# Streaming encoder step: spread activation sums, another order of loads and stores, and split sample products in the feed-forward stage

## The edit

VectorE's five sums of an iteration are spread: one goes into the iteration's second unit, two ahead of the first additions of the next iteration's first unit, two behind them. One difference gets a place of its own (block 7) instead of overwriting a block. The copy of the sample's columns goes from VectorE to ScalarE (`keep_sample`). Stores are split into a first pair (blocks 0 and 7) and a second pair (2 to 6), and the loads of activation steps 4 and 5 and two pieces of w_down go ahead of the last stores, while a third piece goes behind them. In the down stage evictions of a product are spread over steps 0, 2, 3 and 4 of the next one instead of two each in steps 0 and 1; the sample's 88 matmuls are split into three pieces behind the fourth, fifth and sixth product; the sample's closing work moves from the sixth to the seventh product; the seventh product runs four last steps row tile by row tile instead of three; the residual loads come in another order; and in the closing chain a row tile is scaled after the next one's eviction.

```diff
-BLK_A, BLK_S = slice(0, 4), slice(4, 7)
 PRODUCTS = ((5, ("22",), None), (0, ("12", "22"), ALU.subtract), (6, ("11",), None), (3, ("21", "11"), ALU.subtract),
-            (4, ("11", "22"), ALU.add), (2, ("21", "22"), ALU.add), (1, ("11", "12"), ALU.add))
+            (4, ("11", "22"), ALU.add), (2, ("21", "22"), ALU.add), (7, ("11", "12"), ALU.add))
 ACT_EVICTS = (2, 1, 1, 0, 0, 0, 0)
 DVE_EVICTS = (0, 1, 1, 2, 2, 1, 1)
 STEPS = len(PRODUCTS) * FH
-TOGETHER = FH - 3
+TOGETHER = (FH - 3,) * 6 + (FH - 4,)
+EVICT_AT = (0, 2, 3, 4)
+SAMPLE_AT = {3: range(0, 4), 4: range(4, 8), 5: range(8, FH)}
+ROW_AT = (6 * FH + 7, 6 * FH + 8, 6 * FH + 9, 6 * FH + 10)
+ORDER = (0, NBLK, 1, 2, 3, 4, 5, 6, 7)
...
-ORDER = (NBLK, 0, 1, 2, 3, 4, 5, 6, 7)
...
-SQUARES = [(i, 1) for i in range(4)] + [(i, 0) for i in range(4, 8)] + [(NBLK, 0), (NBLK, 1)] + \
-          [(i, 0) for i in range(4)] + [(i, 1) for i in range(4, 8)]
+SQUARES = [(i, 1) for i in range(4)] + [(i, 0) for i in range(4, 8)] + [(0, 0), (NBLK, 0), (NBLK, 1)] + \
+          [(i, 0) for i in range(1, 4)] + [(i, 1) for i in range(4, 8)]
...
-    def store_pair(it):
-        sp.wait_ge(s_made, it * 6 + 6)
+    def put(it, blk, rows, src, stored):
+        dst = act_dram[blk:blk + rows, bass.ds(it, 1), :, :].rearrange("b o p n -> (o p) b n")
+        sp.dma_start(dst, src).then_inc(stored, 16)
+    def store_first(it):
+        sp.wait_ge(s_made, it * 5 + 1)
         sp.sem_inc(passed, 1)
-        for blk, src, stored in ((BLK_A, x_whole[1][:, 0:4, TH:TH + HALF], a_stored),
-                                 (BLK_S, x_whole[1][:, 4:7, 0:HALF], s_stored)):
-            dst = act_dram[blk, bass.ds(it, 1), :, :].rearrange("b o p n -> (o p) b n")
-            sp.dma_start(dst, src).then_inc(stored, 16)
+        put(it, 0, 1, x_whole[1][:, 0:1, TH:TH + HALF], a_stored)
+        put(it, 7, 1, x_whole[1][:, 7:8, 0:HALF], a_stored)
+    def store_second(it):
+        sp.wait_ge(s_made, it * 5 + 5)
+        sp.sem_inc(passed, 1)
+        put(it, 2, 2, x_whole[1][:, 2:4, TH:TH + HALF], s_stored)
+        put(it, 4, 3, x_whole[1][:, 4:7, 0:HALF], s_stored)
...
-        sp.wait_ge(a_stored, 16 * (f + 1))
-        sp.wait_ge(s_stored, 16 * (f + 1))
+        sp.wait_ge(*((a_stored, 32 * (f + 1)) if blk in (0, 7) else (s_stored, 32 * (f + 1))))
...
-    store_pair(0)
+    store_first(0)
     reload(0, 1)
+    store_second(0)
     with sp.Fori(1, NIT - 2) as it:
         reload(it, 0)
-        store_pair(it)
+        store_first(it)
         reload(it, 1)
+        store_second(it)
     reload(NIT - 2, 0)
-    store_pair(NIT - 2)
+    store_first(NIT - 2)
+    store_second(NIT - 2)
+    store_first(NIT - 1)
     load_weights(0)
     for q in range(4):
         load_act(q)
-    for n in range(1, 4):
+    for n in range(1, 3):
         load_weights(n)
-    store_pair(NIT - 1)
-    for q in range(4, STEPS):
+    for q in range(4, 6):
         load_act(q)
-        if q % 2 and 4 + (q - 5) // 2 < len(CHUNKS):
-            load_weights(4 + (q - 5) // 2)
+    store_second(NIT - 1)
+    for q in range(6, STEPS):
+        load_act(q)
+        if q % 2 and 3 + (q - 7) // 2 < len(CHUNKS):
+            load_weights(3 + (q - 7) // 2)
         if q == 10:
-            sp.wait_ge(a_stored, 16 * NIT)
+            sp.wait_ge(a_stored, 32 * NIT)
+            sp.wait_ge(s_stored, 32 * NIT)
             for half in range(2):
                 sp.dma_start(post(half), norm_ffn_post[0:1, half * HALF:(half + 1) * HALF].to_broadcast([P, HALF])
                              ).then_inc(gains_loaded, 16)
...
             sp.wait_ge(g_done, UNIT * FT)
             for o in range(3):
                 load_x1(o)
-        if q == 5 * FH + 9:
-            store_y(0)
-            load_x1(3)
-    for o in range(1, NT):
+        if q in ROW_AT:
+            store_y(ROW_AT.index(q))
+            load_x1(ROW_AT.index(q) + 3)
+    for o in range(len(ROW_AT), NT):
         store_y(o)
         if o + 3 < NT:
             load_x1(o + 3)
-    for n in range(3):
-        sp.wait_ge(y_stored[n], 16 * sum(2 if NRT <= ORDER[o] < NBLK else 1 for o in range(n, NT, 3)))
+    sp.wait_ge(y_stored, 16 * (NT + NRT))
...
+    def keep_sample(it, e):
+        act.wait_ge(a_step, unit(it, e) * 10 + 10)
+        act.activation(s_act[:, e, bass.ds(it, 1), :].rearrange("p o (h s) -> p (o h) s", h=2),
+                       x_whole[1][:, 2 * e:2 * e + 2, TH + HALF:TOKENS], ACT.Copy).then_inc(s_kept, 1)
     def step(it, e, ahead, head=True):
         nxt = (it, 1) if e == 0 else (it + 1, 0)
         if head:
             copy_v(it, e)
             w_round(it, e, 6)
+        keep_sample(*((it, 0) if e else (it - 1, 1)))
...
-        if p and f < 2:
-            evict(p - 1, 2 * f)
-            evict(p - 1, 2 * f + 1)
+        if q == 4:
+            keep_sample(NIT - 1, 1)
+        if p and f in EVICT_AT:
+            evict(p - 1, EVICT_AT.index(f))
         if p == 2 and 3 <= f < 7:
             square(f - 3, 1)
         if p == 4 and 3 <= f < 7:
             square(f + 1, 0)
-        if p == 5 and f == 2:
+        if p == 6 and f in (1, 4, 5, 6):
+            square((1, 4, 5, 6).index(f), 0)
+        if p == 6 and f == 2:
+            root(0)
             sample_out()
-        if p == 5 and f in (3, 4):
-            square(NBLK, f - 3)
-        if p == 5 and f == 5:
+        if p == 6 and f == 3:
+            square(NBLK, 0)
+            square(NBLK, 1)
+        if p == 6 and f == 4:
             root(NBLK)
-        if p == 6 and f in (1, 3, 5, 7):
-            square(f // 2, 0)
-        if p == 6 and f in (2, 4, 6, 8):
-            root(f // 2 - 1)
+        if p == 6 and f in (5, 6, 7):
+            root(f - 4)
...
-    def sample():
+    def sample(fs):
         for n in range(len(CHUNKS) - 3, len(CHUNKS)):
             w_landed(pe, n)
-        pe.wait_ge(s_made, 6 * NIT)
+        pe.wait_ge(s_kept, 2 * NIT)
         pe.wait_ge(a_step, 10 * (FT - 1) + 6)
-        for f in range(FH):
+        for f in fs:
             for j in range(4):
                 last = pe.matmul(SBANK[j * DEC:(j + 1) * DEC, :], s_act[:, j % 2, f, :], w_piece(f"{j % 2 + 1}{j // 2 + 1}", f),
                                  start=(f == 0), stop=(f == FH - 1))
-        last.then_inc(y_done, 1)
+        if fs[-1] == FH - 1:
+            last.then_inc(y_done, 1)
...
-        for f in range(TOGETHER):
+        for f in range(TOGETHER[p]):
             for r in range(NRT):
                 down(p * FH + f, r)
         for r in range(NRT):
-            for f in range(TOGETHER, FH):
+            for f in range(TOGETHER[p], FH):
                 down(p * FH + f, r)
-        if p == 4:
-            sample()
+        if p in SAMPLE_AT:
+            sample(SAMPLE_AT[p])
...
-            dve.wait_ge(a_stored, it * 16)
+            dve.wait_ge(s_kept, it * 2 - 1 + e)
+            dve.wait_ge(*((s_stored, it * 32) if e else (a_stored, it * 32)))
...
-    def sums(it):
+    def act_sum(it, dst, a, b, op):
+        act_of = x_whole[1][:, 0:4, TH:TH + HALF]
+        out = act_of[:, 2, :] if dst == 2 else x_whole[1][:, dst, 0:HALF]
+        dve.tensor_tensor(out, act_of[:, a, :], act_of[:, b, :], op).then_inc(s_made, 1)
+    def first_sum(it):
+        dve.wait_ge(a_step, unit(it, 0) * 10 + 10)
+        if not isinstance(it, int) or it:
+            dve.wait_ge(a_stored, it * 32)
+        act_sum(it, 7, 1, 0, ALU.subtract)
+    def two_sums(it):
         dve.wait_ge(a_step, unit(it, 1) * 10 + 10)
         if not isinstance(it, int) or it:
-            dve.wait_ge(s_stored, it * 16)
-        act_of = x_whole[1][:, 0:4, TH:TH + HALF]
-        for dst, a, b in ((4, 0, 3), (5, 0, 2), (6, 1, 3)):
-            dve.tensor_tensor(x_whole[1][:, dst, 0:HALF], act_of[:, a, :], act_of[:, b, :], ALU.add).then_inc(s_made, 1)
-        for dst, b in ((1, 0), (2, 3)):
-            dve.tensor_tensor(act_of[:, dst, :], act_of[:, dst, :], act_of[:, b, :], ALU.subtract).then_inc(s_made, 1)
-        dve.tensor_copy(s_act[:, :, bass.ds(it, 1), :].rearrange("p e o (h s) -> p (e o) h s", h=2),
-                        x_whole[1][:, 0:4, TH + HALF:TOKENS].rearrange("p (e h) s -> p e h s", h=2)).then_inc(s_made, 1)
+            dve.wait_ge(s_stored, it * 32)
+        act_sum(it, 4, 0, 3, ALU.add)
+        act_sum(it, 5, 0, 2, ALU.add)
+    def last_sums(it):
+        act_sum(it, 6, 1, 3, ALU.add)
+        act_sum(it, 2, 2, 3, ALU.subtract)
     def step(it, e, last=False):
-        for m in (1, 2):
-            for c in range(2):
-                v_add(it, e, c, m)
+        if e:
+            first_sum(it)
+        else:
+            two_sums(it - 1)
+        for c in range(2):
+            v_add(it, e, c, 1)
+        if not e:
+            last_sums(it - 1)
+        for c in range(2):
+            v_add(it, e, c, 2)
         for c in range(2):
             silu_2(it, e, c)
         if last:
...
                 act_low(q)
                 low(q)
         finish(it, e)
-        if e == 1:
-            sums(it)
+        if last:
```

(52 more changed lines are left out.)

## The program it belongs to

```
def rms_norm(x, g):
    y = x * lax.rsqrt(jnp.mean(x * x, axis=-1, keepdims=True) + EPS)
    return y * g

def swiglu(h, w_gate_up, w_down):
    gate, up = jnp.split(h @ w_gate_up, 2, axis=-1)
    return (jax.nn.silu(gate) * up) @ w_down

xp = xp + rms_norm(mix, norm_mix_post[l])
xp = xp + rms_norm(swiglu(rms_norm(xp, norm_ffn_pre[l]), w_gate_up[l], w_down[l]), norm_ffn_post[l])
```

## Where the time went without the edit

| what | value |
|---|---|
| measured time, median of 3 runs | 1561.56 us (1560.32 to 1561.59) |
| the profiled execution's own time | 1562.47 us |
| its span in the trace | 1560.7 us |
| TensorE matmuls busy | 1483.7 us, 95% of the span |
| VectorE busy | 963.6 us, 62% |
| ScalarE busy | 701.6 us, 45% |
| GpSimd busy | 582.3 us, 37% |
| mean granted TensorE clock | 0.988 |

### One profiled run, no edit

One profiled execution on the slowest core, in us unless ns is written; L12 is line 12 of the kernel. 1 busy time (PEld: TensorE's weight loads), 2 busy tenths in 40 slices (PEclk: granted clock), 3 DMA queues, 4 the chain that ended last, 5 costly groups with the idle time before them and its releaser, 6 DMA issues. The chain is left out here.

```text
span 1560.7 us, 28530 instructions
## 1 busy us (share of the span) xinstructions
PE 1483.7 (95%) x10202; PEld 1370.8 (88%) x10202; DVE 963.6 (62%) x1522; ACT 701.6 (45%) x1570; POOL 582.3 (37%) x407
## 2 busy tenths in 40 slices
PE   6999999999999999999997899999999999999996
PEld 5899999989899998997787899999999998788674
DVE  6574473655836457645458555666666565667888
ACT  6354364564745547534335333333333332554353
POOL 2201102002020111442211877777777781414441
PEclk9999999999999999999998999999999999999999
DMA  6112112121121220545221133333323325932225
GB/s 196 49 51 72 53 42 70 52 69 56 37 68 55 65 78 20 177 152 181 71 82 58 51 102 101 101 101 101 97 78 101 92 83 205 339 95 85 84 91 203
DMA packets 153616, 150.68 MB, mean 97 GB/s; under 512 B 15960, under 2 KB 118656, under 8 KB 153536
## 3 DMA queue, kind: packets, MB, share of 16 engines
q1 hardware_dynamic: 146624, 140.96, 29.1%
q10 hardware_dynamic: 6912, 8.65, 1.6%
HBM read 107.60 MB, written 41.99 MB: 96 GB/s over the span
## 5 line engine op out<-in xcount | busy, mean ns | idle before, releaser
L2089 PE MATMUL m_ya<-f_xc,w_hi 128*128 128x264 f32 x704 | 145.6, 289 | 16.1 <-DVE f_temps L2337 12.2
L902 POOL TENSOR_TENSOR w_lo<-w_raw,w_hi 128x1024 fp32r<-128x1024 f32 x19 | 46.2, 2440 | 278.5 <-ACT w_hi L930 278.5
L1821 ACT ACTIVATE w_hi<-w_raw 128x512 fp32r<-128x512 f32 x88 | 55.6, 633 | 205.8 <-POOL w_raw L1741 205.8
L2089 PE MATMUL m_yb<-f_xc,w_hi 128*128 128x264 f32 x704 | 144.1, 285 | 0.8 <-DVE f_xc L2251 0.8
L1746 POOL TENSOR_TENSOR w_lo<-w_raw,w_hi 128x512 fp32r<-128x512 f32 x88 | 122.8, 1405 | 36.9 <-ACT w_hi L1821 36.9
L2089 PEld LDWEIGHTS m_ya<-f_xc,w_hi 128*128 128x128 f32 x704 | 116.1, 191 | 18.5 <-DVE f_temps L2337 12.8
L2089 PEld LDWEIGHTS m_yb<-f_xc,w_hi 128*128 128x128 f32 x704 | 116.2, 190 | 1.0 <-DVE f_xc L2251 1.0
L1229 DVE TENSOR_TENSOR_SCAN b_fail<-b_fail 128x128 f32<-128x128 f32 (+8 forms) x72 | 93.2, 1294 | 38.7 <-ACT b_fail L958 38.6
L2114 PE MATMUL m_ya<-x_hi 128*128 128x512 f32 x396 | 109.3, 397 | 1.3 <-DVE x_hi L2396 1.3
L1805 POOL TENSOR_TENSOR x_whole<-f_wd_rest 128x512 f32<-128x512 f32 x43 | 66.5, 1550 | 104.7 <-DVE x_hi L2396 104.7
L329 POOL TENSOR_TENSOR w_lo<-w_raw,w_hi 128x1024 fp32r<-128x1024 f32 x15 | 36.2, 2412 | 181.0 <-ACT w_hi L365 180.9
(11 more groups left out here) (334 smaller groups left out, 4679.5 us busy)
## 6 DMA issues: line engine op xcount, KB each, us to landing
f_raw<-act_scratch SPq DMA_DIRECT2D x77, 256.0 KB, 2.7
w_raw<-in_w_in_dram SPq DMA_DIRECT2D x32, 512.0 KB, 3.9
f_raw<-in_w_gate_up_dram SPq DMA_DIRECT2D x22, 512.0 KB, 8.1
f_raw_odd<-in_w_gate_up_dram SPq DMA_DIRECT2D x22, 512.0 KB, 4.4
act_scratch<-x_whole SPq DMA_DIRECT2D x11, 1024.0 KB, 4.3
m_gate<-gate_scratch SPq DMA_DIRECT2D x16, 528.0 KB, 4.2
act_scratch<-x_whole SPq DMA_DIRECT2D x11, 768.0 KB, 6.9
f_wd_rest<-in_w_down_dram SPq DMA_DIRECT2D x7, 1024.0 KB, 8.7
```

Source lines behind the costliest of these rows:

```text
L902: pool.tensor_tensor(w_lo[:, SLOT[j % NU], :, :], w_raw[:, 1, SLOT[j % NU], :, :], w_hi[:, SLOT[j % NU], :, :].bitcast(F32), ALU.subtract) ...
L1821: act.activation(w_flat(m, 0), whole, ACT.Copy).then_inc(w_rounded, 1)
L2089: last = pe.matmul(BANK[m][c][:, 0:CH], w_slot(m, w)[:, k, :], left(m, x, k, c), start=(m < 3 and k == 0 and n == 0), stop=(k == 3 and n = ...
```

## Forecast, written ahead of the run

TensorE was taken to bound both changed stages, with its idle time and the tail to be won: 13.5 + 6.5 + 2 - 1 + 1.5 = 22.5 us, so 1539 us, 8 times in 10 between 1531 and 1552 us.

## Measured

Faster: a run takes 1.3% less time than it did.

The changed kernel takes 1539.71 us, the median of four runs (1539.11 to 1540.54), against 1560.94 us before: a ratio of 0.9867 with a 95% interval of 0.985 to 0.9884, so it is faster by 1.3%. The profiled execution took 1540.54 us and has a span of 1538.7 us. All times here are of executions in the chip's fast state; one execution, of the kernel with the sums and the copy put back on VectorE, fell in its slow state (1812.92 us at a granted clock of 0.752) and is left out.

The account below looks back on a forecast made before the run.

Parts of the forecast that it names:

- Gate-and-up: Gate-and-up stage: three sums, about 5 us, leave the path of an addition 1.4 us late; 13.5 us gained over 10 iterations.
- Start of the down stage: First down product: two steps loaded ahead cover most of a 6.0 us wait and slow matmuls; 6.5 of about 7.5 us.
- Seams between the products: Down products: wider evictions and the sample pieces at the seams hide about 2 us.
- Seventh product: Last down product: VectorE also gets the sample's closing work and four late steps must be ready sooner; loss of 1 us.
- Tail: Behind the last matmul: the last eviction starts 4.7 us late; scaling one row tile later overlaps the chain, gaining 1.5 us.
- The way to the other side: Moved sums make a later product wait, the sixth load leaves the gap, VectorE costs the last product 5 us: 1566 us.

## Looking back

### Why the prediction was right, and which terms were off

The forecast was 1539 us, a saving of 22.5 us; the kernel takes 1539.71 us, 21.2 us less than before (1560.94), and the span of its trace shrank by 22.0 us. The main cause of the gain is in the gate-and-up stage: once an iteration, TensorE waited 1.4 us for an addition on VectorE that stood behind five sums and a copy of the sample's columns. The stage went from 485.8 to 471.3 us in the traces, 14.5 of the 22.0 us. With the sums in one block and the copy behind them on VectorE again, the stage took 485.1 us and the kernel 1552.65 us: 13.8 of the 14.5 us came back, and the other 0.7 us stay open.

**Gate-and-up, forecast 13.5 us, measured 14.5.** The place and the size were right: a wait of 1.4 us can give back no more than itself. What the prediction named as the lever, three sums of 1.7 us each leaving the path, was enough but not needed. Moving the copy to ScalarE is enough too: with all five sums in one block and only the copy moved, the stage took 471.7 us and the kernel 1541.35 us; with the sums spread and the copy on VectorE, 470.6 us and 1538.87 us. The prediction looked at the large pieces of the block and did not ask which small piece alone nearly equalled the lateness: the copy, 1.2 us of 1.4. The 0.2 us that should be left per iteration did not show as a wait.

**Start of the down stage, forecast 6.5 us, measured 7.2.** The place was right: activation loads stood behind the last stores, and the gap also left the next matmuls slow (2.93 us for six, where six later take 1.39). With the last stores alone put back ahead of the loads, the first product took 36.5 us against 31.3 (31.2 to 31.3 in every run that kept the new order), so the order gives 5.2 us. The other 2 us were not settled; the piece of w_down that is loaded later is a candidate that was not tried alone.

**Seams between the products, forecast 2 us, measured 1.2.** The later evictions and the pieces of the sample's products were to hide 2 us. TensorE's waits for VectorE there fell from 2.1 to 1.7 us; no run tried these edits alone.

**Seventh product, forecast a loss of 1 us, measured a loss of 5.3.** This is the term that failed, by its size; its direction was right. The prediction gave two reasons: the sample's closing work now falls into this product, and four late steps, done row tile by row tile, have to be ready sooner. The late steps weigh: with three instead of four, the product took 36.0 us instead of 39.8. The closing work hardly does: with it back in the sixth product the seventh took 38.6 us, within the 38.4 to 39.9 us of the runs that leave this product alone, and 0.7 us less of waiting.

TensorE goes through a step of one row tile in 0.7 us, a step of four in 2.8 us, and VectorE had the step after the eighth ready only at 1517.3, 1.8 us after TensorE could have used it. Then the granted clock, a term that the prediction did not have, fell to 0.50 for 4 us, after 12 us in which TensorE was busy for 7.19 us; with three late steps it stayed at 1.00. The waits in this product grew by 2.8 us (4.5 to 7.3), and the slow matmuls behind them cost about as much: 21 of them took 7.7 us from start to start, where at full clock they take 4.9. In all six traces with the wait of 1.77 us the next nine matmuls were slow (3.66 to 4.21 us); in the one without it they took 2.25.

Two more waits, of 1.40 and 1.37 us, stood in every version with the new order of scaling, and for them there was a third reason that the prediction did not name. A scaling and a weighing of a finished row tile now fall into one step, so VectorE's rests come 4.4 us apart where TensorE needs 2.8 us for a step; before, the two alternated, and the rests came 3.0 and 3.8 us apart. The scalings themselves are no slower than before (two in 2.47 us, before 2.46). This is read from the timelines; no run put the old order back.

**Tail, forecast 1.5 us, measured 3.7.** Scaling a row tile after the next one's eviction was to give 1.5 us. The fourth late step helps there too, which the prediction left out: the row tiles end 2.8 us apart, VectorE's chain for one fits into that, and the last eviction starts at the last matmul's end instead of 4.7 us behind. With three late steps the tail was 9.4 us against 8.0 (11.7 before), so 2.3 of the 3.7 us come without the fourth late step. That step costs 3.8 us in the product and gives 1.4 in the tail; the kernel with three took 1536.89 us, at a ratio to before of 0.9838 (0.9822 to 0.9854) against 0.9867 (0.985 to 0.9884). The intervals just overlap; the stages in the traces say 2.4 us, while the seventh product alone varied by 1.5 us between runs that leave it as it is.

That the total came out so close is luck in part: a loss that was 4.3 us too small and a gain at the seams that was 0.8 us too large met gains that were too small by 1.0, 0.7 and 2.2 us, and 0.7 us ahead of the stages that has no term. The way to the other side, as the prediction told it, had three parts. Two did not come: no wait moved to a later product of the unit, and the activation loads that still followed the stores left 0.6 us of wait, at the product's last step, where 6.0 us had been. The third did: the crowded VectorE cost the last product 5.3 us, where that story had 5.

### What to carry to other kernels

Here a wait of 1.4 us went when 1.2 us of work left its path, and what else was moved bought margin and no time. So compare each piece of the block with the wait, not the block, and move the cheapest one to an idle engine first. When work is gathered to shorten a tail, ask whether the engine that prepares its operands can keep the faster pace just ahead of it: VectorE, busy for 11.89 of 12.00 us there, did not feed four late steps, and the tail gave back less than half of what the product lost. The operand buffers were not the limit: ScalarE had rounded that late step by 1514.7 and the next two by 1516.8, while VectorE, busy with two scalings, began its rests at 1515.94.

### What the runs showed of the hardware

A copy of 128x64 elements on VectorE took 0.19 us where GpSimd was idle and 1.26 us beside GpSimd's additions; the sums of two SBUF tensors of 128x512 took 0.69 us and 1.77 us. The shortest and the median time of one of these sums in the kernel before (duration in ns: min/median/max):

```profile
L2374 DVE TENSOR_TENSOR x_whole<-x_whole x33: 685/1772/1780, 892.3 to 1314.9; 128x512 f32<-128x512 f32 x33
```

A GpSimd instruction took 1.72 to 1.74 us beside these sums and 1.28 to 1.29 us right behind them, so both lose. The Trainium skill, in "SBUF — State Buffer", section "Who interferes with whom", says that a VectorE instruction with two SBUF inputs contends with a GpSimd instruction that reads SBUF, and that a copy can in its two-port mode; the times here agree. In the seventh product two scalings, which also read two SBUF tensors, took 2.47 us while GpSimd added blocks of w_down from 1505.79 on, and 1.42 us where GpSimd had no work left:

```profile
1505.73 2.47 DVE L2487 SCALAR_TENSOR_TENSOR w_raw<-w_raw,f_stat,f_x_back 128x512 f32<-128x512 f32 x2
1505.79 1.86 POOL L1821 TENSOR_TENSOR x_whole<-f_wd_rest 128x512 f32<-128x512 f32 x1 [3.50 <-DVE x_hi L2444]
...
1514.61 1.42 DVE L2487 SCALAR_TENSOR_TENSOR w_raw<-w_raw,f_stat,f_x_back 128x512 f32<-128x512 f32 x2
```

The copies on ScalarE show no such spread: a half of the sample's columns took 0.21 to 0.23 us in all 22 of them.
